# Windowed attention: separate waits for the small tables, and later key pieces split inside the block loop

**Trace summary.** One profiled execution on the slowest core, in us unless ns is written; L12 is line 12 of the kernel. 1 busy time (PEld: TensorE's weight loads), 2 busy tenths in 40 slices (PEclk: granted clock), 3 DMA queues, 4 the chain that ended last, 5 costly groups with the idle time before them and its releaser, 6 DMA issues. The chain is left out here.

```text
span 5379.8 us, 53744 instructions
## 1 busy us (share of the span) xinstructions
PE 4261.1 (79%) x19636; PEld 3351.3 (62%) x19636; DVE 2699.1 (50%) x3703; ACT 1519.2 (28%) x2259; POOL 1224.4 (23%) x921
## 2 busy tenths in 40 slices
PE   7758996786796998677697999999864756664998
PEld 1446885565485887566475788888634645552776
DVE  1434943776344763577456433000036866675464
ACT  2232102665122111555222123211143421112231
POOL 0321110111111110111021111111006934442454
PEclk9878998788897999788898999999987877776999
DMA  7433113211433121311253112211123132225543
GB/s 291 150 96 111 73 75 106 53 48 52 144 131 115 57 80 71 92 48 42 83 196 114 71 70 86 98 70 70 61 100 133 29 116 68 68 68 178 182 174 108
DMA packets 264284, 534.57 MB, mean 99 GB/s; under 512 B 24248, under 2 KB 143056, under 8 KB 245520
## 3 DMA queue, kind: packets, MB, share of 16 engines
q1 hardware_dynamic: 226272, 363.47, 20.7%
q0 software_dynamic: 37824, 168.62, 8.3%
HBM read 371.02 MB, written 160.99 MB: 99 GB/s over the span
## 5 line engine op out<-in xcount | busy, mean ns | idle before, releaser
L561 PE MATMUL in_ps<-h,in_wp 128*128 128x512 f32 x6624 | 1505.0, 390 | 9.6 <-POOL in_wp L718 9.6
L561 PEld LDWEIGHTS in_ps<-h,in_wp 128*128 128x128 f32 x6624 | 1245.3, 188 | 269.3 <-POOL in_wp L718 10.9
L1691 PE MATMUL out_ps<-out_y,out_wp 128*128 128x512 f32 x3072 | 723.2, 397 | 80.3 <-ACT out_y L1586 67.3
L1691 PEld LDWEIGHTS out_ps<-out_y,out_wp 128*128 128x128 f32 x3072 | 586.8, 192 | 216.5 <-issue 73.3
L688 DVE SCALAR_TENSOR_TENSOR cy<-cu,in_cw,cy 128x2048 f32<-128x2048 f32 x120 | 314.5, 2621 | 4.3
L1624 POOL TENSOR_TENSOR out_wp<-out_w,out_wp 128x2048 fp32r<-128x2048 f32 (+1 forms) x48 | 194.1, 4048 | 443.5 <-ACT out_wp L1580 443.4
L1076 DVE TENSOR_TENSOR att_pT<-att_T,att_pT 128x512 fp32r<-128x512 f32 x320 | 221.0, 691 | 98.2 <-ACT att_pT L1000 97.8
L718 POOL TENSOR_TENSOR in_wp<-in_w,in_wp 128x1024 fp32r<-128x1024 f32 x75 | 201.9, 2693 | 251.6 <-ACT in_wp L572 216.3
L622 ACT ACTIVATE in_ob<-in_ps 128x2048 f32<-128x2048 f32 x37 | 69.7, 1885 | 664.0 <-PE in_ps L561 664.0
L1055 DVE CUSTOM_DVE_ANT_0 att_S<-att_S,att_mk,att_nsink 128x640 f32<-128x640 f32 x256 | 226.6, 885 | 41.3 <-PE att_S L924 39.7
L766 DVE TENSOR_TENSOR hi_wp<-hi_w,hi_wp 128x512 fp32r<-128x512 f32 x8 | 4.9, 685 | 459.6 <-ACT hi_wp L786 459.6
(11 more groups left out here) (465 smaller groups left out, 6976.4 us busy)
## 6 DMA issues: line engine op xcount, KB each, us to landing
in_w<-in_w_in SPq DMA_DIRECT2D x75, 512.0 KB, 3.6
ada_w<-in_w_ada SPq DMA_DIRECT2D x18, 2048.0 KB, 9.3
gates<-in_ob POOLq DMA_DIRECT2D x36, 1024.0 KB, 4.2
out_w<-in_w_out SPq DMA_DIRECT2D x32, 1024.0 KB, 4.9
att_qf<-q SPq DMA_DIRECT2D x64, 256.0 KB, 4.4
out_yr<-y SPq DMA_DIRECT2D x16, 1024.0 KB, 7.6
x<-out_x POOLq DMA_DIRECT2D x64, 256.0 KB, 2.4
out_yr<-y SPq DMA_DIRECT2D x32, 512.0 KB, 5.8
```

Of the source, the lines that this page charges most:

```text
L561: mm = nc.tensor.matmul(ps[:, q, c * W:(c + 1) * W], wp[:, q, i, k], h[:, j, k, c * W:(c + 1) * W], start=(n + k == 0), stop=(n == 2 and k ...
L1691: mm = nc.tensor.matmul(ps[:, u % NB, :W], wp[:, u % NW, a, k], y[:, c % 2, b, k], start=(i + k == 0), stop=(i == 2 and k == KY - 1))
```

**Old kernel.**

| what | value |
|---|---|
| median of 3 runs | 5381.94 us (5373.4 to 5384.61) |
| profiled execution: time, span | 5381.43 us, 5379.8 us |
| busy over the span | PE 79%, PEld 62%, DVE 50%, ACT 28%, POOL 23% |
| mean granted TensorE clock | 0.879 of full speed |
| L1055 (masked maximum), x256 | 226.6 us busy, 885 ns each |
| L1076 (remainder of probabilities), x320 | 221.0 us busy, 691 ns each |
| 1100 to 1260 us, inside the first windowed attention | PE busy 128.63 us, DVE 120.97 us, ACT 97.73 us of 160 |

**Reference program.**

```python
def windowed_attention(q, k, v, kc, vc, sink):
    ...
    s_loc = jnp.einsum('bnqhgd,bnkhd->bnhgqk', qb, kw).astype(jnp.float32) * scale
    ...
    s_loc = jnp.where(mask[None, :, None, None], s_loc, NEG_INF)
    s_ctx = jnp.einsum('bnqhgd,blhd->bnhgql', qb, kc).astype(jnp.float32) * scale
    ...
    p = jax.nn.softmax(jnp.concatenate([s_loc, s_ctx, s_sink], axis=-1), axis=-1)
    ...
    o = (jnp.einsum('bnhgqk,bnkhd->bnqhgd', p_loc, vw)
         + jnp.einsum('bnhgql,blhd->bnqhgd', p_ctx, vc))
```

**Modification.** Two things move. First, the sink table gets a semaphore of its own (sink_in) and its load goes ahead of the mask's; the two selection tables keep const_in and are loaded after the values, and each user waits where it uses them. VectorE now splits the first key pieces before it waits for the sink and the mask. Second, the burst that split key pieces 2, 3 and 4 ahead of the loop is gone: ScalarE and VectorE each split one piece at step 4 of blocks 0, 5 and 9, two blocks before a block's scores first need it.

```diff
--- before.py
+++ after.py
@@ -823,13 +823,17 @@
         nm, den, sx, rden = (s.sb(n, [P, 2, NH]) for n in ("nm", "den", "sx", "rden"))
         psS, psT, psO = s.ps("S", [P, 2, 2 * CH]), s.ps("T", [P, 2, CH]), s.ps("O", [P, 2, CH])
         k_in, q_in, g_in, stored = s.sems("k_in", len(cuts)), s.sems("q_in", 2), s.sems("g_in", 2), s.sems("stored", 2)
-        mask_in, const_in, v_in, const = s.sem("mask_in"), s.sem("const_in"), s.sem("v_in"), s.sem("const")
+        mask_in, const_in, v_in, const, sink_in = (s.sem(x) for x in ("mask_in", "const_in", "v_in", "const", "sink_in"))
         kled, kparted, vled, vparted, qled, qparted = (s.sem(x) for x in ("kled", "kparted", "vled", "vparted", "qled", "qparted"))
         scored, maxed, expd, shifted, sinked, summed_up, inverted = (
             s.sem(x) for x in ("scored", "maxed", "expd", "shifted", "sinked", "summed_up", "inverted"))
         turned, led, freed, summed, crossed, added, gated, signed = (
             s.sem(x) for x in ("turned", "led", "freed", "summed", "crossed", "added", "gated", "signed"))
         block = s.block()
+
+        def fresh(b):
+
+            return pieces(b + 2) - 1 if win and b + 2 < NB and pieces(b + 2) > pieces(b + 1) else 0
 
         def pieces(b):
             return 1 + ((b + 3) * P - 1) // PIECE + 1 if win else 1
@@ -856,15 +860,15 @@
             for p in range(FIRST):
                 keys(p)
             queries(0)
+            sp.dma_start(nsink[:, 0], sink_d).then_inc(sink_in, 16)
             if win:
                 sp.dma_start(mk[:], mask_d).then_inc(mask_in, 16)
-            sp.dma_start(nsink[:, 0], sink_d).then_inc(const_in, 16)
-            sp.dma_start(sel[:], pick_d[:, 0:4]).then_inc(const_in, 16)
-            sp.dma_start(gsel[:], pick_d[:, 4:4 + P]).then_inc(const_in, 16)
             queries(1)
             if win:
                 sp.dma_start(vf[:, 0:VW], v_d.rearrange("t p d -> p t d")).then_inc(v_in, 16)
             sp.dma_start(vf[:, VW:VW + 2], vc_d.rearrange("t p d -> p t d")).then_inc(v_in, 16)
+            sp.dma_start(sel[:], pick_d[:, 0:4]).then_inc(const_in, 16)
+            sp.dma_start(gsel[:], pick_d[:, 4:4 + P]).then_inc(const_in, 16)
             for p in range(FIRST, len(cuts)):
                 keys(p)
             gates(0)
@@ -951,7 +955,7 @@
             def spread(b):
                 n = b * TU + U + 1
                 pe.wait_ge(freed, n)
-                pe.wait_ge(const_in, 48)
+                pe.wait_ge(const_in, 32)
                 nc.tensor.matmul(psT[:, n % 2], gsel[:], dR[:], start=True, stop=True).then_inc(turned, 1)
 
             for hh in range(NH):
@@ -1016,10 +1020,10 @@
             act.wait_ge(v_in, 32 if win else 16)
             for g in range(2):
                 nc.scalar.activation(vs[:, :, g, g * HD:(g + 1) * HD], vf[:, :, g * HD:(g + 1) * HD], ACT.Copy).then_inc(vled, 1)
-            for p in range(FIRST, len(cuts)):
-                key_heads(p)
             for b in range(NB):
                 for u in range(SL):
+                    if u == 4 and fresh(b):
+                        key_heads(fresh(b))
                     if u == 0 and b >= 1:
                         cross(b - 1, 1)
                     if u < U:
@@ -1078,6 +1082,7 @@
             def pick(b):
                 n = b * TU + U
                 dve.wait_ge(turned, n + 1)
+                dve.wait_ge(const_in, 32)
                 tt(dR[:].rearrange("h (j t) -> h j t", t=P), bcast(psT[0:NH, n % 2, 0:P], 4), bcast(sel[:], P, 2), ALU.mult).then_inc(freed, 1)
 
             def scale_gate(b):
@@ -1093,14 +1098,14 @@
                 rows = slice(g * HD, (g + 1) * HD)
                 tt(sm[rows, b % 2], psO[rows, g], tmp[rows, b % 2], ALU.add).then_inc(added, 1)
 
-            dve.wait_ge(const_in, 48)
-            nc.vector.tensor_scalar(nsink[:, 1], nsink[:, 0], -1.0, None, ALU.mult).then_inc(signed, 1)
+            if not win:
+                nc.vector.memset(mk[:], 0.0)
+            for p in range(FIRST):
+                key_rest(p)
+            dve.wait_ge(sink_in, 16)
+            nc.vector.tensor_scalar(nsink[:, 1], nsink[:, 0], -1.0, None, ALU.mult).then_inc(signed, 1 if win else 2)
             if win:
                 dve.wait_ge(mask_in, 16)
-            else:
-                nc.vector.memset(mk[:], 0.0).then_inc(signed, 1)
-            for p in range(FIRST):
-                key_rest(p)
             dve.wait_ge(signed, 1 if win else 2)
             for hh in range(NH):
                 maxima(0, hh)
@@ -1109,12 +1114,12 @@
             for g in range(2):
                 hi, lo = slice(g * HD, (g + 1) * HD), slice((1 - g) * HD, (2 - g) * HD)
                 tt(vs[:, :, g, lo], vf[:, :, hi], vs[:, :, g, hi].bitcast(F32), ALU.subtract).then_inc(vparted, 1)
-            for p in range(FIRST, len(cuts)):
-                key_rest(p)
             sum_up(0)
             invert(0)
             for b in range(NB):
                 for u in range(SL):
+                    if u == 4 and fresh(b):
+                        key_rest(fresh(b))
                     if b >= 1 and u < 2:
                         add(b - 1, u)
                     if u < NH and b + 1 < NB:
```

**Estimate beforehand.** In the windowed attention loop VectorE was taken as saturated, and stage-end barriers pass on every change. Per stage -2.2 - 3.9 + 8.1 = +2.0 us, twice +4.0, gave 5384 us, range 5375 to 5393.

**After the run.** Run time stayed within half a per cent, up by 0.28%.

The changed kernel takes 5395.15 us (median of 20 runs, 5390.76 to 5397.34) against 5379.22 us for the kernel before (20 runs, 5373.4 to 5388.16): ratio 1.0028, 95% interval 1.0021 to 1.0035. It is slower by about 16 us. The profiled execution spans 5395.1 us, with the same busy shares as before and a mean granted clock of 0.881. The masked maximum (L1059 here) and the remainder of probabilities (L1080) have kept their length: 886 and 690 ns each, 226.7 and 220.9 us in all.

The account below looks back on a forecast made before the run.

Parts of the forecast that it names:

- The earlier start: Start of each windowed attention: TensorE, released by GpSimd's query remainder instead of kB, begins about 2.2 us earlier.
- the mask for the first table asked for: Start of a windowed attention: the mask, requested first of the small tables, should be there by the earlier start.
- the context attention: Start of the context attention: it may give back a microsecond, beside +4.0 us for the two windowed stages.
- The burst: Ahead of the loop: three later pieces hold VectorE 3.89 us, delaying block 1's row maxima; removal wins about 3.9 us.
- VectorE's delay in the loop: Step 4: VectorE waits for ScalarE's cast till about 1043.2, subtracts 1.3 us; next maximum moves from 1041.80 to about 1044.5.
- each of three insertions costs about 2.7 us, 8.1 in all: Loop of each windowed attention: VectorE is saturated, so three inserted key-piece splits add 8.1 us per stage.
- this fall of the clock: TensorE's step-4 stall could lower its granted clock, adding some microseconds per insertion, up to about 5395 us; no separate chance.

**Why the prediction was wrong.**

The main cause of the 16 us is the place of the later key pieces. Each piece that moves into the loop makes an insertion there: a cast by ScalarE and a subtraction by VectorE. At step 4 of a block VectorE has no gap, and each of the six insertions (three in each of two windowed attentions) made its block 3.4 to 4.1 us longer, typically 27.85 us instead of 23.72. Together that is 23.8 us in the traces, against 12.4 us won ahead of the loop. With the same casts and subtractions at steps 10 and 11 of the same blocks, where ScalarE and VectorE wait for TensorE, blocks 5 and 9 stayed at 23.2 to 23.7 us and the kernel took 5366.86 us, beside 5378.15 us for the kernel before and 5395.15 us for the change as made.

**The earlier start was right.** The forecast was 2.2 us a windowed attention, ended by GpSimd's query remainder. It measured 2.64 and 2.14 us, and TensorE's first matmul is released by that instruction. With the parted waits alone the kernel took 5377.03 us, 0.9989 to 1.0007 of before, and no block grew, so the small tables that arrive later hurt nothing. The forecast took the mask for the first table asked for; in the change the sink comes first (924.77 us, the mask 925.44). The mask was in time all the same: VectorE's first maximum waited 4.86 us for TensorE's scores. Of the context attention the forecast said that it may give back a microsecond. It was 1.4 us shorter in the trace after, but 1.1 us shorter too with the old waits kept, so the parted waits aren't shown to be the cause.

**The burst was right.** The burst is the splitting of three key pieces in a row ahead of the loop. Its removal was put at 3.9 us an attention and measured 3.79 and 3.78.

**VectorE's delay in the loop was right, to the tenth.** The forecast said that VectorE would wait for ScalarE's cast and then subtract, 2.7 us in all. The trace has a wait of 1.37 us and a subtraction of 1.36 us.

**The step that failed is the term "each of three insertions costs about 2.7 us, 8.1 in all" of the sum for one attention.** It priced the delay of VectorE and nothing that the delay does to TensorE. In block 5 of the first windowed attention TensorE stood for 2.46 us; behind that the granted clock was 0.61 and 0.54 in the next two stretches of two microseconds, mostly and then nearly all at the lower level of 1.2 GHz, and the price of the block was 4.13 us: 1.37 of wait, 1.36 of subtraction and 1.40 that goes with the slow matmuls. With the later pieces moved but the old waits kept, one block had the same wait, the same subtraction and a stall of 2.47 us, behind which the clock stayed at 1.00; it lasted 26.45 us, 2.73 us over the usual, and was as long as the other block up to the end of the stall (14.34 us) and 1.40 us shorter behind it. With the casts done ahead of the loop, so that VectorE no longer waited, TensorE's stall was 1.02 us, the clock stayed at full behind it and the block lasted 24.05 us. The prediction had named this fall of the clock, up to 5395 us, but kept it out of the sum of 5384 us, and its range ended below, at 5393. That the measured time meets the 5395 is in part luck: the prediction gave no working for it, and six falls of 1.40 us would lead to about 5392. The trace of before already had TensorE at either level inside one block (granted clock 0.50 from 1106 to 1108 us and 1.00 from 1112 to 1114), so what the slower matmuls cost could have been read there.

The page "TensorE: Matmul & The Clock Gate" of the Trainium skill (section "Part 1: The HAM clock gate") puts it thus: "the default state is throttled, and activity releases the throttle". The rows here agree as to two levels, with 0.28 us for a matmul of 256 columns before the stall and 0.42 us behind it. They also have a stall of 2.47 us without a fall, which that sentence leaves open.

The size of the error follows. The forecast was +2.0 us an attention, +4.0 in all; the traces have +8.56 and +5.33, which is 9.9 us more. The six insertions cost 23.8 us instead of 16.2, which is 7.6 us of it. Nearly all of the remainder, +2.73 us in the first attention and -0.33 in the second, is in blocks that hold no insertion. There the kernel before had three shorter blocks in each attention (23.6, 23.4 and 22.8 us in the first), and the last block lasted about 14.3 us in one attention and 15.7 in the other in either kernel, but not in the same one; that part wasn't isolated by a run.

**What to carry to other kernels.**

Before work is moved out of a burst and into a loop, look for the step of the loop at which its engines wait for another one: here the same six casts and subtractions cost 24 us at a step where VectorE worked without a gap, and nothing at the last two steps of the block. When two engines do the moved work one after the other, put the first part at least a step earlier, or the second engine waits in line with all its other work behind it. And price a stall of TensorE by what its matmuls last afterwards, not by its length alone.

**What the runs showed of the hardware.**

Two stalls of TensorE of the same length, 2.46 and 2.47 us, at the same step and with the same work ahead of them, ended differently: the granted clock was 0.61 and 0.54 in the two stretches behind the one and 1.00 behind the other. So the price of one insertion was 4.13 or 2.73 us. In the two profiles with both the cast and the subtraction at step 4, ten of twelve stalls of 1.88 to 2.48 us were followed by a fall of the granted clock to 0.50; in the profile with the casts ahead of the loop, none of six stalls of 0.47 to 1.04 us was. What decides between stalls of equal length was not found.

Blocks of equal work lasted 23.7 us, but in the kernel before each windowed attention had three in a row that were shorter (23.60, 23.37, 22.79 in the first; 23.65, 23.39, 22.90 in the second), and not at the same place: blocks 4 to 6 in the first, blocks 1 to 3 in the second. With the parted waits alone such a row of blocks stood at blocks 10 to 12 and at blocks 5 to 7. In the changed kernel's profile no row of them occurred. Added up over 24 equal stretches of a block, the granted clock of the kernel before was at its lower level for 6.66 us of a block of 23.72, and for 6.53, 6.29 and 5.72 us of the three shorter ones of the first attention. But with the work at steps 10 and 11 two blocks had 10.1 us of it and lasted 23.71 and 23.73 us, so time at the lower level does not always lengthen a block. Some microseconds of difference between two profiles of this kernel are of that kind.
